# Context stream of the first retrieval layer computed first, its row fetches spread over the first block

### What is the reference?

```python
x = first_block(x, c, ...)            # mixer, FFN, pool mixer, FFN; every layer modulated by silu(c) @ ada_w
# second_block
for layer in range(2):
    mod_l = silu(c_2) @ w_mod[layer] + b_mod[layer]
    mod_c = silu(c_ctx) @ w_mod[layer] + b_mod[layer]
    y_lat, y_ctx = mixer(x, ctx)      # layer 0: mLSTM scan (context first, then latent) and attention over context keys
    x = layernorm(ALPHA * x + g1 * y_lat)
    x = layernorm(ALPHA * x + g2 * peer(x * (1 + sc2) + sh2))
    if not last:                      # the context leaves only layer 0
        ctx = layernorm(ALPHA * ctx + cg1 * y_ctx)
        ctx = layernorm(ALPHA * ctx + cg2 * peer(ctx * (1 + csc2) + csh2))

def peer(h):                          # per token: 8 heads, 16 of 16384 experts each
    q = h @ wq
    s_top, i_top = top_k(q . keys, 16)            # for each of the two key halves
    best, pos = top_k(s_top[0] + s_top[1], 16)
    eid = expert number from pos and i_top
    act = gelu(sum(h * u[eid]))                   # 128 rows of u per token
    return sum((softmax(best) * act) * v[eid])    # 128 rows of v per token
```

### Which lines change?

The program begins with the second block's first modulation, for both columns. Then come the context's own mixer (256 tokens; it keeps keys, values and its modulated input in DRAM for the latent stream) and its selection of experts; both layers of the first block's modulation ride in that mixer, as 96 pieces in two buffers. A head stage then fetches and scores the first 90 u rows of the context's 256. The other u rows, and 211 of the 256 v rows, are spread over the steps of the first block and of the latent mixer by a table: for each step, so many u rows scored on VectorE, so many v rows added on VectorE, and so many on TensorE. u and v rows are fetched separately (512 KB each) into rings of three buffers each. What is left is done after the latent mixer. The latent stream then has a mixer, a selection and a fetch loop of 256 fetches of its own; the second layer's modulation still rides in that loop.

```diff
+class Ride:
...
+    def vector(self, dve, m):
+        look = self.look
+        if m == 1:
+            for batch in self.settled:
+                look.weigh(dve, *batch)
+        for n in self.u[m]:
+            look.score_row(dve, n)
+        for n in self.on_vector[m]:
+            i, e = divmod(n, look.SLOTS)
+            dve.wait_ge(look.s_weighted, look.batch_of[n])
+            dve.wait_ge(look.s_v_landed[n % look.V_RING], 16 * (n // look.V_RING + 1))
+            dve.wait_ge(look.s_out, self.vector_at[n] - 1)
+            look.nc.vector.scalar_tensor_tensor(look.out[:, i, :], look.v_raw[:, n % look.V_RING, :], look.score[:, i, e:e + 1],
+                                                look.out[:, i, :], ALU.mult, ALU.add).then_inc(look.s_out, 1)
+
+    def scalar(self, act, m):
+        look = self.look
+        if m == 0:
+            for batch in self.settled:
+                look.activate(act, *batch)
+        for n in self.on_tensor[m]:
+            i, e = divmod(n, look.SLOTS)
+            k = self.tensor_at[n] - 1
+            act.wait_ge(look.s_weighted, look.batch_of[n])
+            if k >= look.D_RING:
+                act.wait_ge(look.s_summed, k - look.D_RING + 1)
+            look.nc.scalar.activation(look.diag[:, k % look.D_RING, :], look.ident, ACT.Copy,
+                                      scale=look.score[:, i, e:e + 1]).then_inc(look.s_diag, 1)
+
+    def tensor(self, pe, m):
+        look = self.look
+        for n in self.on_tensor[m]:
+            k, i = self.tensor_at[n] - 1, n // look.SLOTS
+            pe.wait_ge(look.s_diag, k + 1)
+            pe.wait_ge(look.s_v_landed[n % look.V_RING], 16 * (n // look.V_RING + 1))
+            for half in range(2):
+                ins = look.nc.tensor.matmul(self.acc[:, self.tiles.index(i), half, :], look.diag[:, k % look.D_RING, :],
+                                            look.v_raw[:, n % look.V_RING, half * 512:(half + 1) * 512],
+                                            start=(n == self.edges[i][0]), stop=(n == self.edges[i][1]), skip_group_check=True)
+            ins.then_inc(look.s_summed, 1)
+
...
+class Lookup:
+
+
+
+    SLOTS = PEER_H * TOPK
+    TOTAL = 2 * SLOTS
+    U_RING, V_RING, D_RING = 3, 3, 4
+
+    def __init__(self, nc, st, uv_rows, ident):
...
+    def ahead(self):
+        u, v = min(self.TOTAL, self.u_done + self.U_RING), min(self.TOTAL, self.v_done + self.V_RING)
+        out = range(self.u_asked, u), range(self.v_asked, v)
+        self.u_asked, self.v_asked = u, v
+        return out
+
+    def ask(self, pool, us, vs):
+        for n in us:
+            i, e = divmod(n, self.SLOTS)
+            if n >= self.U_RING:
+                pool.wait_ge(self.s_scored, n - self.U_RING + 1)
+            self.nc.gpsimd.indirect_dma_start(self.u_raw[:, n % self.U_RING, :], None, self.table,
+                                              bass.IndirectOffsetOnAxis(self.u_index[:, i, e:e + 1], 0)).then_inc(
+                                                  self.s_u_landed[n % self.U_RING], 16)
+        for n in vs:
+            i, e = divmod(n, self.SLOTS)
+            if n >= self.V_RING:
+                pool.wait_ge(*self.released[n - self.V_RING])
+            self.nc.gpsimd.indirect_dma_start(self.v_raw[:, n % self.V_RING, :], None, self.table,
+                                              bass.IndirectOffsetOnAxis(self.v_index[:, i, e:e + 1], 0)).then_inc(
+                                                  self.s_v_landed[n % self.V_RING], 16)
+
+    def score_row(self, dve, n):
+        i, e = divmod(n, self.SLOTS)
+        raw = self.u_raw[:, n % self.U_RING, :]
+        dve.wait_ge(self.s_u_landed[n % self.U_RING], 16 * (n // self.U_RING + 1))
+        self.nc.vector.tensor_tensor_reduce(raw, raw, self.rows[:, i, :], 1.0, 0.0, ALU.mult, ALU.add,
+                                            self.score[:, i, e:e + 1]).then_inc(self.s_scored, 1)
+
+    def settle(self):
...
+        s_zero, s_ready = st.sem("zero"), chooser.s_chosen
+        with nc.Block() as block:
+            @block.gpsimd
+            def _(pool):
+                edge, last = chooser.FIRST * TOPK, HEAD + look.U_RING
+                pool.wait_ge(chooser.s_head, 1)
+                look.ask(pool, range(0, min(edge, last)), ())
+                pool.wait_ge(s_ready, 1)
+                look.ask(pool, range(edge, min(look.SLOTS, last)), ())
+                pool.wait_ge(s_ready, 3)
+                look.ask(pool, range(look.SLOTS, last), ())
+
+            @block.vector
+            def _(dve):
...
+                side = select(1)
+                for n in range(HEAD):
+                    look.score_row(dve, n)
+                    next(side, None)
+                for _ in side:
+                    pass
...
+def look_rest(nc, name, look):
+
+    steps = [(2, 0, 0)] * -(-(look.TOTAL - look.u_done) // 2)
+    if steps:
+        steps[-1] = (look.TOTAL - look.u_done - 2 * (len(steps) - 1), 0, 0)
+        look_stage(nc, name + "_u", look, steps)
+    left = look.TOTAL - look.v_done
+    if left:
+        look_stage(nc, name + "_v", look, [(0, 0, 0)] * 2 + [(0, 1, 1)] * (left // 2) + [(0, 0, 1)] * (left % 2))
+
...
+SPLITS = {
+    "in0": [(2, 0, 0)] * 17, "v0": [(1, 0, 0)] * 2 + [(1, 0, 1)] * 6, "scores0": [(0, 0, 1)] * 8, "swa0": [(1, 0, 0)] * 8,
+    "out0": [(2, 0, 0)] * 8, "norm00": [(0, 0, 0), (0, 0, 4)], "up0": [(1, 0, 0)] * 2 + [(1, 1, 1)] * 20,
+    "down0": [(3, 0, 0)] * 2 + [(3, 2, 2)] * 6,
+    "norm01": [(0, 0, 2), (0, 0, 4)], "pool": [(0, 0, 4), (0, 0, 0)], "norm10": [(0, 0, 2), (0, 0, 4)],
+    "up1": [(1, 1, 1)] * 22, "down1": [(4, 0, 0)] * 2 + [(4, 1, 2)] * 6,
+    "norm11": [(0, 0, 2), (0, 0, 4)], "in2": [(0, 1, 0)] * 17, "v2": [(0, 1, 0)] * 8, "scan2": [(0, 0, 1)] * 8,
+    "out2": [(0, 1, 1)] * 8,
+}
...
+QUOTAS = {"in": [2] * 17, "v": [2, 1, 1, 1, 1, 1, 1, 2], "scan": [1] * 8, "attention": [1, 2] * 4, "out": [4] * 8}
...
+        modulation(nc, "mod20", [(silu2[:], c), (silu1[:], vec("c").unsqueeze(2))], d["w_mod"][0], bias2(0), mods2[0], con("ident"),
+                   (vectors[:], d["vectors"]), [(constants[:], d["constants"]), (x[:, :, 0:T], d["ctx"]), (x[:, :, T:], d["x"])])
+        with Stage(nc, "look") as after:
+            look = Lookup(nc, after, d["peer_uv0"], con("ident"))
+            with Stage(nc, "scoring") as scoring:
+                look.open(scoring)
+                with Stage(nc, "context") as early:
+                    groups = range(6 * D // 512)
+                    room = [a[:, i, h * 512:(h + 1) * 512] for a in (look.out, look.rows, look.v_raw, look.u_raw)
+                            for i in range(a.shape[1]) for h in range(2)]
+                    more = early.sb("sums", [P, 2 * len(groups) - len(room), 512])
+                    room = [a.unsqueeze(1) for a in room + [more[:, i] for i in range(more.shape[1])]]
+                    sums = room[0:len(groups)], room[len(groups):]
+                    with Stage(nc, "hosting") as hosting:
+                        host = Beside(nc, hosting, "host", hosting.sb("ring", [P, 2, 2, 512]))
+                        for layer in range(2):
+                            host.add(d["ada_w"][layer], silu1[:], sums[layer], groups)
+                        context_mixer(nc, d, streams[0], mods2[0], vec, con, host, QUOTAS, kept)
+                    top = early.sb("top", [P, NT, 2 * PEER_H, TOPK])
+                    where = early.sb("index", [P, NT, 2 * PEER_H, TOPK], U32)
+                    chosen = early.sb("first_best", [P, PEER_H, TOPK]), early.sb("first_pos", [P, PEER_H, TOPK], U32)
+                    peer_pick(nc, "peerctx", streams[0], norm(0), mods2[0], (0,), d["peer_wq"][0], d["peer_keys"][0], look.rows, top, where,
+                              chosen, con("ident"), [(sums[i], con("ones"), bias1(i), mods1[i], groups) for i in range(2)])
+                    look_head(nc, "look_head", look, top, where, con("iota"), chosen)
+                first_block(nc, d, streams[1], mods1, vec, con, look)
+            latent_mixer(nc, d, streams[1], mods2[0], vec, con, kept, look)
+            look_rest(nc, "rest0", look)
+            look_close(nc, "close", look, streams[0], mods2[0][:, 5 * KD:, 0:], con("ident"))
+        peer(nc, "peer0", streams[1], norm(0), mods2[0], (1,), d["peer_wq"][0], d["peer_keys"][0], d["peer_uv0"], con("iota"),
+             con("ident"), (c, d["w_mod"][1], bias2(1), mods2[1]))
+        with Stage(nc, "mix1") as mix:
+            h = mix.sb("h", [P, KD, 2 * T])
+            pair = mix.sb("h_hi", [P, KD, 2 * T], F32R), mix.sb("h_lo", [P, KD, 2 * T], F32R)
+            ahead = Ahead(nc, mix, "in", d["gla_w_k_2"])
+            layer_norm(nc, "ln21", x, h, *ln(0, 1), con("mean_of_d"), Next(h, pair, mods2[1], 0, (0, 1), ahead))
+            mixer_c(nc, d, ahead, h, pair, streams[1], mods2[1], vec, con)
+        peer(nc, "peer1", streams[1], norm(1), mods2[1], (1,), d["peer_wq"][1], d["peer_keys"][1], d["peer_uv1"], con("iota"), con("ident"))
```

(69 more changed lines are left out.)

835 lines of the change are left out of this document (503 added, 332 removed).

### What does the profiler show before the change?

How to read it: one execution, slowest core, us unless ns; L and a number is a source line. 1 busy time by engine, 2 the same in 40 slices (tenths; PEclk the granted TensorE clock), 3 DMA queues, 4 the chain that set the end, 5 groups by cost and what they waited for, 6 DMA issues and landing times. The chain is left out here.

```text
span 3927.5 us, 35711 instructions
## 1 busy us (share of the span) xinstructions
PE 2981.9 (76%) x11860; PEld 1785.7 (45%) x11860; DVE 2292.6 (58%) x4972; ACT 1011.0 (26%) x2409; POOL 965.1 (25%) x874
## 2 busy tenths in 40 slices
PE   6658978998977778887777777777695665777776
PEld 1648977946755633332322322222383652222223
DVE  4567857865264676447556755555426478555554
ACT  1335415414343411111111111111333231111112
POOL 0000000000000323344444444444000035444442
PEclk8879988999889889999999999999897878999999
DMA  8515735653101249999999999999320129999996
GB/s 323 179 41 185 241 112 177 228 205 103 35 1 65 75 176 408 422 422 421 422 421 421 421 422 421 422 421 421 145 86 1 65 75 376 421 422 421 422 421 264
DMA packets 171219, 1053.67 MB, mean 268 GB/s; under 512 B 18956, under 2 KB 22668, under 8 KB 64192
## 3 DMA queue, kind: packets, MB, share of 16 engines
q0 software_dynamic: 119808, 838.91, 52.0%
q1 hardware_dynamic: 51264, 213.00, 15.1%
HBM read 1050.79 MB, written 1.05 MB: 268 GB/s over the span
## 5 line engine op out<-in xcount | busy, mean ns | idle before, releaser
L2187 PE MATMUL peer_fetch_summed<-peer_fetch_raw,peer_fetch_diag 128*128 128x512 f32 x3072 | 1437.3, 613 | 503.7 <-ACT peer_fetch_diag L2126 503.7
L2082 DVE CUSTOM_DVE_ANT_0 peer_fetch_raw<-peer_fetch_raw,peer_rows 128x1024 f32<-128x1024 f32 x768 | 940.3, 1225 | 842.5 <-DMA peer_fetch_raw<-in_peer_uv,peer_fetch_experts 841.9
L2187 PEld LDWEIGHTS peer_fetch_summed<-peer_fetch_raw,peer_fetch_diag 128*128 128x128 f32 x3072 | 564.6, 193 | 1366.6 <-ACT peer_fetch_diag L2126 779.8
L1992 POOL DMA_INDIRECT peer_fetch_raw<-in_peer_uv,peer_fetch_experts x768 | 853.4, 1111 | 1184.8 <-PE peer_fetch_summed L2187 1060.2
L2117 ACT ACTIVATE peer_fetch_gelu<-peer_fetch_score 128x2 f32<-128x2 f32 x384 | 78.1, 203 | 1616.0 <-DVE peer_fetch_score L2082 1616.0
L2126 ACT ACTIVATE peer_fetch_diag<-all_constants,peer_fetch_gelu 128x128 f32<-128x128 f32 x768 | 260.1, 386 | 0.3
L1907 POOL TENSOR_TENSOR peer_keys_lo<-peer_pick_wq_raw,peer_keys_hi 128x256 fp32r<-128x256 f32 x8 | 5.6, 729 | 904.9 <-ACT peer_keys_hi L1871 904.9
L120 PE MATMUL ffn_up_acc<-first_h_hi,ffn_up_hi 128*128 128x256 f32 x704 | 199.6, 284 | 29.3 <-DVE ffn_up_lo L968 29.3
L120 PE MATMUL ffn_up_acc<-first_h_lo,ffn_up_hi 128*128 128x256 f32 x704 | 199.2, 283 | 0.0
L120 PE MATMUL ffn_up_acc<-first_h_hi,ffn_up_lo 128*128 128x256 f32 x704 | 199.2, 283 | 0.0
L120 PEld LDWEIGHTS ffn_up_acc<-first_h_hi,ffn_up_hi 128*128 128x128 f32 x704 | 134.5, 191 | 30.0 <-issue 30.0
(11 more groups left out here) (565 smaller groups left out, 4759.2 us busy)
## 6 DMA issues: line engine op xcount, KB each, us to landing
in_up_raw<-in_w_up SPq DMA_DIRECT2D x88, 512.0 KB, 4.4
mod_weights<-in_ada_w SPq DMA_DIRECT2D x24, 1024.0 KB, 7.7
first_h<-in_ada_w POOLq DMA_DIRECT2D x48, 512.0 KB, 5.4
peer_fetch_next_raw<-in_w_mod SPq DMA_DIRECT2D x24, 1024.0 KB, 8.9
ffn_down_raw<-in_w_down SPq DMA_DIRECT2D x32, 704.0 KB, 6.6
peer_pick_wq_raw<-in_peer_wq SPq DMA_DIRECT2D x32, 512.0 KB, 3.3
peer_fetch_raw<-in_peer_uv,peer_fetch_experts POOLq DMA_INDIRECT x768, 18.3
in_in_raw<-in_ab_w_in SPq DMA_DIRECT2D x17, 512.0 KB, 5.6
```

Source lines behind the costliest of these rows:

```text
L1992: nc.gpsimd.indirect_dma_start(raw[:, n % ring].rearrange("p c d -> p (c d)"), None, uv_rows, bass.IndirectOffsetOnAxis(index[:, i, e:e + ...
L2082: nc.vector.tensor_tensor_reduce(raw[:, n % ring, 0, :], raw[:, n % ring, 0, :], rows[:, i, :], 1.0, 0.0, ALU.mult, ALU.add, score[:, i, e ...
L2187: ins = nc.tensor.matmul(summed[:, i % 2, half, :], diag[:, n % dring, :], raw[:, n % ring, 1, half * 512:(half + 1) * 512], start=(e == 0 ...
```

### How fast was the old version?

| | |
|---|---|
| median of the runs | 3926.57 us |
| profiled execution, its span | 3927.5 us |
| TensorE busy | 2981.9 us (76%) |
| VectorE busy | 2292.6 us (58%) |
| GpSimd's DMA queue | 838.91 MB, 52.0% of the DMA engines' time |
| first modulation, to its last weight issue | 0 to 84 us |
| second modulation, 795 to 875 us | DMA share 0.55 |
| selection for both streams, 1256 to 1435 us | VectorE busy 125.00 us, DMA share 0.22 |
| second layer's mixer, 2770 to 3130 us | DMA share 0.15 |
| second layer's fetch loop, 3249 to 3900 us | DMA share 0.99, 413 GB/s |

### What was predicted before the run?

The prediction took the first retrieval layer's fetch loop to be bound by the DMA engines. Costs of 11+385+120+195+250+100 = 1061 us against 900 saved gave 4085 us; it forecast 4070, range 3930 to 4170.

### Faster or slower?

The edit cost 13.4% of the run time.

The kernel took 4452.81 us (median of 4 runs, 4442.42 to 4462.02) against 3927.13 us before: ratio 1.1339, 95% interval 1.1319 to 1.1358. 3930 to 4170 us was forecast.

What follows compares the result with a forecast made beforehand.

Steps and rivals of the forecast that it cites:

- What the new order saves: Fetch loop, latent mixer, second modulation and second selection together: about 900 us saved, before the costs bought back earlier.
- The fetch loop: First retrieval layer: taking out the context's 256 fetches saves about 637 us of 1335.
- The context mixer: New mixer hosting 96 pieces of modulation weights through two buffers, about 3.4 us each: about 385 us added.
- The bare latent mixer: Latent mixer cut to one stream: falls from 381 us to about 260.
- Terms of the sum before the riding: First modulation 11 us, context mixer 385, context selection 120 and head 195, against about 900 us saved.
- selection and head together: Before the first block: context selection 120 us, and exposed head scoring 90 rows at about 2 us each, 195 us.
- What rides in the first block: 166 u rows on VectorE and v rows on TensorE exceed the idle time of bound stages: 250 us added.
- the rest: The last 45 v rows, left over from the stages: about 100 us added.
- the fast ending: Landing hides in the slack; context mixer 300 us, head 155, riding 130, rest 60: 3850 us; chance of faster 0.2.

### Why the prediction failed

**The main cause.** The kernel became 526 us slower because the rows that ride beside the first block and the latent mixer come through rings of three buffers, and the engines of the host stages, which run their own lists in order, stand still until a row has landed. With the rows' work kept and their fetches left out it took 4007.8 us: 445 us of the 4452.8 exist only when the rows are fetched. With no rows beside the stages at all it took 3772.4 us, so the work itself is another 235 us, and the new order of stages alone saves 155 us of the 3927.1 before; -155, 235 and 445 make up the 526 us but for rounding.

That the ring is what costs is shown directly in the two up stages (the wide projections of the first block's FFNs), which hold 139 of the 445 us. A fourth v buffer, taken from u, brought the first of them from 224.6 to 166.9 us, and giving each step's first v row to TensorE instead of VectorE brought it to 169.3 us; its work without fetches takes 158.0. TensorE's waits for landing rows there fell from 44.5 us to 5.4 and 6.9. For the other 306 us the waits in the traces point the same way, but no run isolates them.

**A rise of 143 us was forecast, and it was 526.** The time lay 283 us above the upper end of the range.

**What the new order saves: about right.** The fetch loop was to lose 637 us and lost 620 (1335 to 715). The context mixer, priced by pieces of modulation weights through two buffers at 385 us, took 353. The bare latent mixer, forecast at 260 us, took 257 when no row rode in it. Terms of the sum before the riding came to -189 us; measured -155. The head is what was short: selection and head together took 378 us and not 315. A row took 2.26 us and not 2.0, where the forecast's own figures, 5.4 us of landing and 1.2 of VectorE over three buffers, give 2.2. And in the head's first 70 us VectorE was busy 66.5 us, mostly with the selection: only 14 of the 90 rows were scored in it.

**What rides in the first block: the step that failed.** It was priced by engine time alone: rows that don't fit in the idle time of bound stages, 250 us. It measured 495 us (1203 against 708 for the first block without rows). The work alone was 153 us of it (861 against 708), less than forecast. The waits for landing, which had been counted for the head and the pieces of weights, were not counted where the rows ride, and with what follows from them they were 342 us more (1203 against 861). The forecast named landing there only as something that might hide in the slack; no term of the 250 us is worked out from it. With two v rows per step and three buffers the look-ahead is one and a half steps: TensorE's row could be asked for only after VectorE's use in the step before. In the case followed in the trace it was asked for 1.1 us after that use, behind a u row in GpSimd's list, landed 7.0 us later, and TensorE stood 6.2 us for it. This came in every second step.

**The waits spread.** They were not TensorE's alone: behind its 6.2 us VectorE stood 8.5 us. And the clock fell: after that wait the granted clock was 0.50, the 1.2 GHz level, and the four records of the v row took 3.75 us; those of the next row, with no wait before it, took 1.88 us at 1.00, the 2.4 GHz level. Over the first block the granted clock was 0.93 with the work alone and 0.84 with the fetches, and TensorE was busy 828 us instead of 742 with the same instructions. So some 87 of the 342 us are the slower clock and not the waits themselves.

**The rows in the latent mixer and the rest**: 100 us were forecast for the rest and none for the rows in the mixer. Together they cost 182 us (439 against 257), 80 of it work and 102 what the fetches add. The rest stage took 115 us of it. It held 41 v rows, not the 45 of the forecast: the table deals 215 of the 256 v rows to the stages, and not 211.

**Two slips of arithmetic.** The terms sum to 4085 us and 4070 was forecast, without a reason. And the fast ending named at 3850 us is 3803 by its own terms (776 us of costs against 900 saved). Neither bears on the miss.

**Bandwidth or depth.** Half of each row's bytes took 217 us off, so the size matters; but five buffers for the u rows, at full size and with the v rows left out, brought a row in the head from 2.26 to 1.66 us, and the DMA share there from 0.69 to 0.84. Three buffers didn't fill the DMA engines, and at 1.66 us it was GpSimd's issuing, fetch behind fetch, that set the pace. In the first up stage a fourth v buffer let the same bytes through at 290 GB/s instead of 215. The size of a row matters because it is part of how long a row takes to land: when TensorE's late row was on its way the DMA engines were busy 0.85 of the time, in a burst. The Trainium skill, page "DMA: Bandwidth & Descriptors", section "Anatomy of one DMA — SWDGE (gpsimd) path", gives a DMA from GpSimd about 2.0 us plus its bytes over 436 GB/s, an estimate of 3.2 us for 512 KB and 2.6 for 256 KB. The trace has 5.1 and 3.5 us with three in flight. So the part that goes with size is larger here, 1.6 us for 256 KB against 0.6 in the estimate. The landing also grew with the fetches in flight: 4.3 us for 512 KB with two buffers, 6.0 with five.

**Left open.** The down stages, which hold another 139 of the 445 us, didn't gain as the up stages did. The first one took 212 us (141 with the work alone), 208 with four v and two u buffers, and 219 with TensorE's row first; the second 191, 190 and 177. They take three or four u rows and three or four v rows per step, as many as a ring holds or more. The waits moved instead of going. In the change VectorE waited 25.5 us for u rows there and TensorE 22.6 us for v rows. With a v buffer more and a u buffer less TensorE's wait was 0.7 us and VectorE's 55.3. With TensorE's row first VectorE waited 64.1 us for v rows. So late rows hold these stages too. But half the bytes brought the first to 176 us, weights were waited for as well (14.4 us in the change), and no run with both rings deeper at full size says how much bandwidth has in it. Nor did any run change the order in which GpSimd asks for rows.

### What carries over to other kernels?

Work that rides beside another stage has to be priced twice, by the engines' free time and by its own round trip. A ring gives at most its number of buffers per round trip (landing counted from the issue, plus use, plus what the issuing engine has to do first), and that has to be held against the rows that a step wants; an engine that runs its list in order passes each late row on to the stage that hosts it. Work out for every consumer which earlier use frees its buffer, since in a shared ring the order in which rows are dealt can be worth as much as a buffer: in the first up stage it was 55 us against 58. And leave out first the rows, then only their fetches: two runs split the loss into order, work and what the fetches add.

### What did the runs show of the hardware?

- Rows fetched as 4 KB pieces filled the DMA engines more per byte than the 8 KB ones: in the head 222 GB/s at a share of 0.69 (222 / 0.69 = 322 GB/s for a full share), with five buffers 285 at 0.84 (339), in the fetch loop 407 at 0.99 (411). With 2 KB pieces 133 GB/s at 0.48 (277). By these shares, fetching u and v apart takes more DMA time for the same bytes.
- The time to land grew with the fetches in flight: 4.3, 5.1 and 6.0 us (median) for 512 KB with two, three and five buffers in the head. The time per row fell less than in proportion to the buffers: 2.93, 2.26, 1.66 us.
- GpSimd's issue of an indirect fetch took 0.94 us in some cases and 1.74 in others of the same line; over all 256 u fetches the mean was 1251 ns, against 1111 in the fetch loop. With five buffers in the head (680 to 750 us) the median was 1310 ns, with 0.3 us between fetches and 1.8 us of waiting in all: there the issue is the limit.
- After an idle stretch of 6.2 us TensorE worked at the 1.2 GHz level (granted clock 0.50 from 1240.6 to 1244.4 us) and was back at 2.4 GHz (1.00) from 1250.6 to 1252.6 us.
